# All eight expert-search heads of a tile in its own search stage, instead of six there and two in the next tile's projections

**Profiler page.** The page is one execution under the profiler, slowest core; times in us unless marked ns, Lnnn a source line. Parts: engine busy times, 40 slices in busy tenths (PEclk is TensorE's granted clock), DMA queues, the critical chain, the costliest instruction groups (busy, mean ns, idle before and its releaser), DMA issues.

```text
span 3638.0 us, 35399 instructions
## 1 busy us (share of the span) xinstructions
PE 2462.7 (68%) x11810; PEld 1286.2 (35%) x11810; DVE 2375.9 (65%) x6243; ACT 411.0 (11%) x951; POOL 2368.8 (65%) x2118
## 2 busy tenths in 40 slices
PE   6747656678767786576657676577657776666566
PEld 5633223343434334342324333343234333323201
DVE  3586476677676775867477665867477665856742
ACT  1101000013100231111000110011000110000000
POOL 0146676567755777667766677667756777577876
PEclk8767878788878988888878888788878888776779
DMA  5588989999999999999999999999999999999999
GB/s 176 192 299 333 406 292 411 373 368 381 395 404 396 362 353 392 382 404 395 397 411 377 401 399 411 378 412 400 397 394 376 403 397 408 389 404 372 340 392 372
DMA packets 376058, 1358.95 MB, mean 374 GB/s; under 512 B 61123, under 2 KB 72579, under 8 KB 350531
## 3 DMA queue, kind: packets, MB, share of 16 engines
q0 software_dynamic: 304128, 1107.43, 78.4%
q1 hardware_dynamic: 71746, 249.26, 17.6%
HBM read 1350.21 MB, written 6.31 MB: 373 GB/s over the span
## 4 chain that ended last, share of the span: by engine, by line
DMA 30%; POOL 26%; PE 20%; DVE 10%; issue 10%; SPq 3%; ACT 1%; DVEq 0%; POOLq 0%; ACTq 0%
DMA v_ring<-down_rows,codesT 18%; POOL u_ring L663 13%; POOL v_ring L674 13%; DMA wbuf<-weights 9%; PE ps L744 8%; PE ps L718 7%; DMA u_ring<-up_rows,codes 3%; DVE u_ring L1475 2%; DVE arena L1445 2%; PE ps L910 2%; SPq L570 1%; PE ps L963 1%; SPq L585 1%; DVE idx L1445 1%; DVE top_c L1445 1%
## 5 line engine op out<-in xcount | busy, mean ns | idle before, releaser
L1475 DVE CUSTOM_DVE_ANT_0 u_ring<-u_ring,xn 128x1024 f32<-128x1024 f32 x1056 | 1263.4, 1220 | 718.3 <-DMA u_ring<-up_rows,codes 717.6
L663 POOL DMA_INDIRECT u_ring<-up_rows,codes x1056 | 1200.9, 1137 | 623.0 <-issue 308.0
L674 POOL DMA_INDIRECT v_ring<-down_rows,codesT x1056 | 1166.7, 1105 | 633.7 <-PE ps L718 319.1
L718 PE MATMUL ps<-v_ring,Z 128*32 128x512 f32 x4096 | 1049.7, 765 | 671.6 <-DMA v_ring<-down_rows,codesT 506.3
L744 PE MATMUL ps<-wbuf,xT 128*128 128x256 f32 (+1 forms) x2016 | 531.1, 429 | 178.2 <-DMA wbuf<-weights 150.5
L718 PEld LDWEIGHTS ps<-v_ring,Z 128*32 128x32 f32 x4096 | 175.1, 124 | 1312.6 <-DMA v_ring<-down_rows,codesT 842.1
L744 PEld LDWEIGHTS ps<-wbuf,xT 128*128 128x128 f32 (+1 forms) x2016 | 411.4, 211 | 320.4 <-DMA wbuf<-weights 146.5
L910 PE MATMUL ps<-xT,wbuf 128*128 128x128 f32 (+1 forms) x2304 | 320.2, 298 | 46.1 <-DMA wbuf<-weights 45.3
L910 PEld LDWEIGHTS ps<-xT,wbuf 128*128 128x128 f32 x2304 | 300.8, 212 | 131.9 <-issue 82.9
L1445 DVE MAX8 vals<-arena 128x8 f32<-128x128 f32 (+1 forms) x288 | 69.1, 281 | 110.1 <-ACT arena L1285 109.2
L866 PE MATMUL ps<-kT,qT 96*128 96x512 f32 (+3 forms) x192 | 86.9, 565 | 27.7 <-DVE nb L1449 19.3
(11 more groups left out here) (294 smaller groups left out, 2107.7 us busy)
## 6 DMA issues: line engine op xcount, KB each, us to landing
wbuf<-weights SPq DMA_DIRECT2D x198, 1024.0 KB, 8.4
u_ring<-up_rows,codes POOLq DMA_INDIRECT x1056, 9.4
v_ring<-down_rows,codesT POOLq DMA_INDIRECT x1056, 9.7
wbuf<-weights SPq DMA_DIRECT2D x9, 768.0 KB, 7.5
resid<-x_prompt SPq DMA_DIRECT2D x8, 512.0 KB, 6.8
table<-decay_in SPq DMA_DIRECT2D x8, 512.0 KB, 10.6
wbuf<-weights SPq DMA_DIRECT2D x8, 512.0 KB, 6.7
table<-ffn_w SPq DMA_DIRECT2D x8, 512.0 KB, 7.3
```

Source lines behind the costliest of these rows:

```text
L663: pool.indirect_dma_start(out=u_ring[:, i % U_RING, :], out_offset=None, in_=up_rows, in_offset=bass.IndirectOffsetOnAxis(ap=codes[:, t % ...
L674: pool.indirect_dma_start(out=v_ring[:, v % V_RING, :], out_offset=None, in_=down_rows, in_offset=bass.IndirectOffsetOnAxis(ap=codesT[:, t ...
L718: mm = pe.matmul(acc[32 * c:32 * c + 32, half, :], (Zs if t == TILES else Z)[:, at:at + GS], v_ring[:, v % V_RING, half * 512:(half + 1) * ...
L1475: dve.tensor_tensor_reduce(u, u, xn[:, t % 2], 1.0, 0.0, ALU.mult, ALU.add, dots[:, k:k + 1]).then_inc(dot_done, 1)
```

**Old kernel.**

- median of three runs: 3639.83 us (3636.9 to 3643.85)
- profiled execution: 3639.78 us, span 3638.0 us
- TensorE matmul busy: 2462.7 us (68%)
- VectorE busy: 2375.9 us (65%)
- GpSimd busy: 2368.8 us (65%)
- ScalarE busy: 411.0 us (11%)
- DMA, mean: 374 GB/s
- gathers (software queue), share of 16 DMA engines: 78.4%
- loads and stores (hardware queue), share: 17.6%
- chain that ended last: DMA 30%, GpSimd 26%, TensorE 20%, VectorE 10%, issue 10%

**Reference program.**

```python
q = (xb @ w_peer_q).reshape(n, PEER_HEADS, 2, PEER_QDIM // 2)      # 8 heads, two halves of 128
s1 = jnp.einsum('nhd,kd->nhk', q[:, :, 0], sub_keys1)              # 128 keys
s2 = jnp.einsum('nhd,kd->nhk', q[:, :, 1], sub_keys2)
v1, i1 = lax.top_k(s1, 16)
v2, i2 = lax.top_k(s2, 16)
cand = (v1[..., :, None] + v2[..., None, :]).reshape(n, 8, 256)
vs, ic = lax.top_k(cand, 16)
experts = e1 * 128 + e2                                            # 8 heads x 16 = 128 per row
g = jax.nn.softmax(vs, axis=-1)
act = gelu(jnp.einsum('nd,nhkd->nhk', xb, peer_u[experts]))
return jnp.einsum('nhk,nhkd->nd', g * act, peer_v[experts])
```

**Patch.**

`HEADS_HERE` becomes eight, so that step s of the search holds head s-1 for all of steps 1 to 8, and `norm_in` of the next tile moves from step 6 to step 8, before head 7. The two heads leave `project`; its sites, and the slots due at each, stay. The other engines' programs are unchanged.

```diff
-            HEADS_HERE = 6
+            HEADS_HERE = H
...
             def project(t, n, slots):
-                def head_before(h):
-                    if 0 < t < TILES:
-                        peer(t - 1, h, P, lambda: None)
                 turned_copy(t, 0, n, attn_wc)
...
                 latents(t, n)
                 slots()
-                head_before(6)
-                slots()
-                head_before(7)
+                slots()
                 slots()
                 latents_turned(t, n)
```

**Estimate beforehand.** The prediction took DMA engines, kept nearly full by gathers and weight loads, as the bound. Late starts of at most 55 us, about half coming back, left 25 us of loss: 3664 us, 8 in 10 between 3624 and 3696.

**After the run.** New time over old: 1.0153, so slower.

The changed kernel takes 3699.78 us (median of 8 runs, 3688.1 to 3717.29) against 3643.47 us of the kernel before on the same chips: ratio 1.0153, 95% interval 1.0129 to 1.0177. The change costs 56 us. The profiled execution took 3698.76 us, 59 us more than that of before.

The account below looks back on a forecast made before the run.

Parts of the forecast that it names:

- Two heads, 16 us, in front of the copy: End of a tile's search on VectorE: two heads of about 8 us each move the copy from 2762.81 to about 2779.
- They cost nothing where they stood, because TensorE waits on weights there: In the projections: the two heads cost nothing, as TensorE waits on weights, 8.53 us of one load, and that wait stays.
- TensorE starts some 8 us later, 55 us in all at most: Start of the projections: TensorE starts some 8 us after 2771.73, no weights moving meanwhile; at most 55 us over seven changes.
- About half comes back, which leaves 25 us: Search end and projections: gathers refill drained rings, weight loads share DMA with fewer gathers; 3 to 4 us per tile remain.
- The strongest way to the other side: Search end: dots between heads feed gathers, regaining about 2 us at each of seven changes; 3625 us; faster by over 0.2%: 0.25.

**Why the prediction was wrong on the size and right on the mechanism.**

The main cause, outright: VectorE works in program order, and the change puts two search heads of about 8 us each in front of its copy of the next tile's turned input, which TensorE's projections read. TensorE then starts the next projections late, and no weights load meanwhile. With the eight heads left where the change puts them and the copy alone (with the normalisation before it) moved ahead of the last head, the kernel took 3657.45 us against 3644.48 us of before; the change takes 3699.78 us. With the two heads taken away from the dots (VectorE's products with gathered expert rows) but put ahead of the copy it took 3704.98 us.

The forecast was slower, 3664 us within 3624 to 3696; measured were 3699.78 us, outside. There are seven changes from one prompt tile to the next; late start means how much later than before the first projection piece starts there, and tile time runs from one tile's search to the next one's. Point by point:

- *Two heads, 16 us, in front of the copy.* Right: over the seven tile changes the copy comes 15.8 us later on average (110.7 us in sum).
- *They cost nothing where they stood, because TensorE waits on weights there.* Right: in the seven projections TensorE's matmuls waited for weights 111.7 us before and 110.9 us after, and from their first piece to the first piece of the next stage, the queries, the projections became only 8.6 us shorter in sum (471.6 to 463.0 us). The reading behind it was not quite right: 8.53 us is the time of one load on the chain, while TensorE itself stood idle for 3.47 us before the next piece, because it worked off gathered rows during the rest.
- *TensorE starts some 8 us later, 55 us in all at most.* Right at the change that it was read from (6.4 us) and at the three before it (8.0, 9.0, 8.3), too small at the first three (15.7, 8.7, 13.4). In the kernel before, TensorE's first piece came 8.6 to 8.8 us behind the copy at the last four changes, because TensorE was still waiting for gathered rows and working them off; this slack swallowed half of the delay. At the first three it was 0.7, 4.5 and 6.3 us. One change stood for seven: 55 us "at most" became 69.5 us.
- *About half comes back, which leaves 25 us, since the projections begin with landed rows and the weight loads share the DMA engines with fewer gathers.* This is the step that failed. Of 69.5 us of late start 64.3 us stand in the tile times. The weight loads did not become quicker: behind the first piece of the seventh change the next load took 8.81 us, where it had taken 8.53 us, and the waits for weights stayed (111.7 and 110.9 us). Only at the last four changes did the tiles win part of the delay: 31.7 us of late start, 23.4 us of longer tiles.
- *The strongest way to the other side, the dots spread between the heads fill the dip of the DMA engines.* It did not happen: at the seventh change, where the kernel before moves 254 GB/s for 10 us, the changed kernel moves 252 and then 302 GB/s over 20 us.

Over the whole run, output projections included and weight loads of TensorE counted with its matmuls, the wait for weights is unchanged too. Here are the kernel before and then the changed one (idle us before the pieces, times, by what ended it):

```profile
  DMA wbuf<-weights: 297.0, 87
  issue: 65.0, 73
  DVE xT L1449: 57.9, 10
```

```profile
  DMA wbuf<-weights: 296.5, 82
  DVE xT L1449: 150.0, 22
  issue: 64.9, 74
```

The wait that grew is the one for VectorE's copies, from 57.9 to 150.0 us; it counts matmuls and weight loads of TensorE, which wait side by side, so about half of the growth of 92 us is time. The matmuls' own waits for the copy of the turned input grew from 22.0 to 64.5 us. The rest of the late start lies ahead of it, where TensorE now waits for the normalised input (7.60 us at the seventh change). That wait alone is not the cause: with only the normalisation put back to where it was, the wait for the copy grew to 89.5 us and the kernel took 3696.09 us.

The Trainium skill, in "PSUM — Partial Sum Buffer", section "Engine vs sequencer instructions", says that the queues of ScalarE, VectorE and GpSimd are strictly first in, first out. The trace agrees for VectorE: TensorE had turned the input by 2822.9, and the copy came at 2833.54, behind the head and the dots that stand before it in the program. The Trainium skill also speaks, in "Perfetto Trace Analysis", section "Optimizing Scalar/DVE Operations", of ScalarE and VectorE causing bubbles on other engines without being saturated. The trace agrees that this happens: VectorE is busy 64% of the span, and TensorE waits for it. The section's advice for that is to break up instructions; here it was enough to move the copy ahead of a head, with no instruction changed in kind.

What stays open: with the copy ahead of the last of eight heads 13 us remain (3657.45 us against 3644.48) although the first pieces start 9.6 us earlier in sum than before, and with one head moved instead of two (3660.43 us against 3645.26) the tiles grow by 16.7 us more than the late starts explain. With the copy ahead, the heads among the dots seem to hold back gathered rows: TensorE waits 8 us for them behind the first piece at each of the last four changes, under 1 us before. But those four tiles take as long as before, and the loss stands in the first three, where no run isolated its cause. Open is also why, with the two heads ahead of the copy and none among the dots, more seems to come back: 81.8 us of late start, 59.1 us of longer tiles.

**What to carry to other kernels.**

Before moving work on an engine that is not the bottleneck, look for the first instruction behind the new place that another engine waits for: that handoff is delayed by about the full length of the work (15.8 us here for 16), and the price is about the delay less the slack that the consumer shows there today. Read that slack at every repetition of the stage, not at one; here it was 8.8 us at the last change and 0.7 at the first. If the work has to go there, put the handoff ahead of it: that, with the normalisation that it needs, brought back 43 of 56 us. And do not count on a resource that idles during the delay to catch up afterwards unless a wait behind the delay can be named that gets shorter.

**What the runs showed that was not expected.**

The late start gave the gathers time to run ahead, and that bought almost nothing: TensorE's wait for weights in the projections stayed at 111 us, though around the start of the seventh projections the DMA engines had run at 252 to 302 GB/s for 20 us, after 409 GB/s in the 10 us before. And moving one head instead of two costs about a quarter of the loss, not half (15 of 56 us), since at the last four changes the slack behind the copy is as long as one head.
